# Splitting the four fullest experts of a mixture-of-experts loop into two pairs with 64 token slots a pass

**Profile.** How to read it: one execution, slowest core, us unless ns; L and a number is a source line. 1 busy time by engine, 2 the same in 40 slices (tenths; PEclk the granted TensorE clock), 3 DMA queues, 4 the chain that set the end, 5 groups by cost and what they waited for, 6 DMA issues and landing times.

```text
span 2085.4 us, 34142 instructions
## 1 busy us (share of the span) xinstructions
PE 1908.7 (92%) x12885; PEld 1505.6 (72%) x12889; DVE 962.0 (46%) x1942; ACT 729.3 (35%) x1154; POOL 702.0 (34%) x552
## 2 busy tenths in 40 slices
PE   7989999999999999999998988885799999889966
PEld 6778989988888999987776874432478678644424
DVE  6462436634652446613765364331348653643322
ACT  5655444335555344332233221221132232222212
POOL 6457747885676647860002100000000030000000
PEclk9999999999999999999999999997899999999988
DMA  7335435553335345535321077899734202677993
GB/s 240 102 101 163 141 121 183 189 194 122 125 119 183 120 144 191 187 126 184 122 81 61 2 302 286 328 418 421 291 137 162 74 28 111 259 324 318 387 420 141
DMA packets 172759, 396.75 MB, mean 190 GB/s; under 512 B 20271, under 2 KB 114882, under 8 KB 147782
## 3 DMA queue, kind: packets, MB, share of 16 engines
q1 hardware_dynamic: 169302, 390.20, 50.8%
q0 software_dynamic: 3312, 4.55, 0.7%
HBM read 398.96 MB, written 3.28 MB: 193 GB/s over the span
## 4 chain that ended last, share of the span: by engine, by line
PE 73%; DMA 8%; DVE 6%; SPq 4%; ACT 3%; DVEq 2%; issue 2%; ACTq 1%; POOL 0%; POOLq 0%
PE ps L1046 11%; PE ps L1047 11%; PE ps L1048 10%; PE ps L1371 9%; PE ps L1764 6%; DMA weight_ring<-in_w 5%; SPq L953 3%; PE ps L1786 2%; PE ps L1544 2%; DVEq L2313 2%; PE ps L1133 1%; PE ps L1207 1%; DMA last_pair<-in_w 1%; PE ps L1618 1%; PE ps L1143 1%
## 5 line engine op out<-in xcount | busy, mean ns | idle before, releaser
L2263 POOL TENSOR_TENSOR weight_ring<-weight_ring 128x512 fp32r<-128x512 f32 x460 | 629.3, 1401 | 292.1 <-ACT weight_ring L1861 274.5
L1046 PE MATMUL ps<-weight_ring 128*128 128x256 f32 (+1 forms) x1648 | 497.9, 302 | 8.3 <-DVE acts L2387 5.3
L1047 PE MATMUL ps<-acts,weight_ring 128*128 128x256 f32 x1216 | 344.1, 283 | 0.0
L1048 PE MATMUL ps<-weight_ring 128*128 128x256 f32 x1216 | 341.4, 281 | 0.0
L1046 PEld LDWEIGHTS ps<-weight_ring 128*128 128x128 f32 x1648 | 312.4, 190 | 27.9 <-issue 18.2
L1861 ACT ACTIVATE weight_ring<-weight_ring 128x2048 fp32r<-128x2048 f32 x126 | 238.5, 1910 | 136.7 <-PE ps L1048 129.3
L1047 PEld LDWEIGHTS ps<-acts,weight_ring 128*128 128x128 f32 x1216 | 231.2, 190 | 1.7 <-issue 1.4
L1048 PEld LDWEIGHTS ps<-weight_ring 128*128 128x128 f32 x1216 | 232.2, 191 | 0.0
L1371 PE MATMUL ps<-acts,weight_ring 128*128 128x272 f32 x896 | 213.6, 397 | 1.4 <-ACTq L2210 1.4
L1371 PEld LDWEIGHTS ps<-acts,weight_ring 128*128 128x128 f32 x896 | 171.2, 192 | 39.5 <-issue 2.4
L2291 POOL CAST row_of<-slot_token 128x1 uint32 (+1 forms) x23 | 4.2, 184 | 549.8 <-DVE slot_token L2962 549.8
(11 more groups left out here) (501 smaller groups left out, 3542.2 us busy)
## 6 DMA issues: line engine op xcount, KB each, us to landing
weight_ring<-in_w SPq DMA_DIRECT2D x112, 1024.0 KB, 18.9
weight_ring<-in_w_gate_up SPq DMA_DIRECT2D x44, 1024.0 KB, 5.1
weight_ring<-in_w_in SPq DMA_DIRECT2D x16, 2048.0 KB, 8.9
acts<-in_w SPq DMA_DIRECT2D x32, 1024.0 KB, 23.0
weight_ring<-in_w_down SPq DMA_DIRECT2D x22, 1024.0 KB, 4.9
weight_ring<-in_x_wkv SPq DMA_DIRECT2D x16, 1024.0 KB, 5.3
spare<-in_w SPq DMA_DIRECT2D x16, 1024.0 KB, 26.1
h_area<-in_w SPq DMA_DIRECT2D x16, 1024.0 KB, 25.4
```

Source lines behind the costliest of these rows:

```text
L1046: nc.tensor.matmul(o, wh, xh, start=start, stop=False)
L1047: nc.tensor.matmul(o, wh, xr, start=False, stop=False)
L1048: return nc.tensor.matmul(o, wr, xh, start=False, stop=stop)
L2263: nc.gpsimd.tensor_tensor(r12(w), w, r12(high[:, n % HIGH, part]).bitcast(F32), ALU.subtract).then_inc(rest_ready, 1)
```

**Old kernel.**

| | before |
|---|---|
| time, median of 3 (lowest to highest) | 2090.48 us (2078.68 to 2090.94) |
| profiled execution | 2087.53 us, span 2085.4 us |
| granted TensorE clock, mean | 0.964 |
| TensorE busy | 1908.7 us (92%) |
| VectorE busy | 962.0 us (46%), 1942 instructions |
| DMA | 396.75 MB, mean 190 GB/s |
| expert loop, layer 0 | 10 passes, first gate activation at 1279.38 us, last at 1485.61 us |
| expert loop, layer 1 | 11 passes, first at 1840.84 us, last at 2050.84 us |

**Task.**

```python
def hier_moe(h, w_grp, b_grp, w_rtr, b_rtr, w1, w3, w2):
    t = h.reshape(-1, d)                                   # 272 x 1024
    grp_prob = jax.nn.softmax((t @ w_grp).astype(F32) + b_grp, axis=-1)
    g_prob, g_sel = lax.top_k(grp_prob, 1)
    ...
    e_prob, e_sel = lax.top_k(jax.nn.softmax(in_grp, axis=-1), 2)
    gate = g_prob * e_prob / jnp.sum(e_prob, -1, keepdims=True)
    expert_id = g_sel * 8 + e_sel
    combine = jnp.sum(jax.nn.one_hot(expert_id, 32) * gate[..., None], axis=1)
    hid = jax.nn.silu(jnp.einsum('td,edf->tef', t, w1)) * jnp.einsum('td,edf->tef', t, w3)
    y = jnp.einsum('tef,efd->td', hid * combine[..., None], w2)   # w1, w3: 1024 x 256, w2: 256 x 1024
```

**Change tried.** The 24 sorted experts now form seven groups: two pairs and five groups of four. A pair gives each of its two experts two of the four 32-slot blocks of a pass, so 64 tokens a pass, and has six loads in place of twelve. The third and fourth fullest are group 2, the fullest two are group 5. Loads are numbered through a list of all items, and the rule that load n waits for the owner of load n - 22 stays. The bookkeeping ahead of the loop and in each pass is widened to nine groups.

```diff
+        FIRST_OF = (0, 4, FIXED + 2, FIXED + 4, FIXED + 8, FIXED, FIXED + 12, FIXED + 16, FIXED + 20)
+        WIDE = (2, 5)
+        SIZES = [2 if g in WIDE else 4 for g in range(9)]
+        ITEMS = [(g, m) for g in range(9) for m in range(3 * SIZES[g])]
         def expert_slot(g, m):
-            return (12 * g + m) % XS
+            return ITEMS.index((g, m)) % XS
...
+                    for i in range(XS, len(ITEMS)):
+                        g, m = ITEMS[i]
+                        g0, m0 = ITEMS[i - XS]
...
+                        if m0 < 2 * SIZES[g0] and (g0, "up") not in waited:
+                            last = sp.value_load(steps[0:1, l, g0 + 11:g0 + 12], min_val=0, max_val=1000)
+                            sp.wait_ge(loop_full[UP], up_use(last, l, 1))
...
+                        expert_load(g, m, experts)
...
                 def expert_step(s, g):
+                    same = 4 // SIZES[g]
...
-                                                    expert_weights(g, 2 * j, 2)...
+                                                    expert_weights(g, 2 * (j // same), 2)...
...
-                for g in range(8):
+                for g in range(9):
...
-                nc.vector.tensor_scalar(group_max[:, FIXED // 4:8], sorted_keys.rearrange("p (g j) -> p g j", j=4)[:, :, 0], 1.0 / 32, None, ALU.mult)
+                for g in range(FIXED // 4, 9):
+                    first = FIRST_OF[g] - FIXED
+                    nc.vector.tensor_scalar(group_max[:, g:g + 1], sorted_keys[:, first:first + 1], SIZES[g] / 128, None, ALU.mult)
...
                 def select_ordered(s):
+                    nc.vector.scalar_tensor_tensor(out=rank_shift..., scalar=pass_at[:, bass.ds(s, 1)], in1=wide_at..., op0=ALU.add, op1=ALU.mult)
+                    settle()
+                    nc.vector.tensor_tensor(rank4, rank4, rank_shift.unsqueeze(1).broadcast_to([P, 3, 4]), ALU.subtract)
...
                 nc.vector.drain().then_inc(order_ready, 1)
+                for g in range(FIXED // 4, 9):
+                    first = FIRST_OF[g] - FIXED
+                    same = 4 // SIZES[g]
+                    nc.vector.tensor_copy(order[:, 4 * g:4 * g + 4]..., sorted_experts[:, first:first + SIZES[g]]...)
+                nc.vector.tensor_scalar(wide_at[:, :], group_at[:, :], float(WIDE[0]), None, ALU.is_equal)
+                settle()
+                nc.vector.scalar_tensor_tensor(out=wide_at[:, :], in0=group_at[:, :], scalar=float(WIDE[1]), in1=wide_at[:, :], ...)
                 slots_out(start + 1, up_use(start, l, 0))
```

More of the change, by code:

```diff
@@ L46 @@
 PATTERNS = ((128, 1), (512, 4), (2048, 16))
-MAX_STEPS = DEPTH * (8 + 2 * S2 // 32) + 3
+MAX_STEPS = DEPTH * (9 + 2 * S2 // 32) + 3
 NO_TOKEN = 512.0
@@ L230, in build @@
         rank = sb("rank", [P, 3, NE], stack=second)
[L231 to L235, removed]
+        starts = sb("starts", [P, 10], stack=second)
+        steps = sb("steps", [P, DEPTH, 20], I32, stack=second)
         tok = sb("tok", [P, 4, 16], stack=second)
@@ L245, in build @@
         logits = sb("logits", [P, 3, 36], stack=second)
+        counts_area = logits[:, :, :].rearrange("p n c -> p (n c)")
+        group_max, passes, spans = (counts_area[:, at:at + 9] for at in (0, 9, 18))
+        over_edge = counts_area[:, 27:27 + 72].rearrange("p (g e) -> p g e", g=9)
+        over_group = counts_area[:, 27:27 + 81].rearrange("p (g h) -> p g h", g=9)
         grp8 = sb("grp8", [P, 3, 8], stack=second)
@@ L282, in build @@
         step_group = sb("step_group", [P, MAX_STEPS], I32, stack=second)
-        spans = sb("spans", [P, 8], stack=second)
+        wide_at = sb("wide_at", [P, MAX_STEPS], stack=second)
         group_at = sb("group_at", [P, MAX_STEPS], stack=second)
@@ L289, in build @@
         e_silu, e_hid = e_pair[:, 0:DE], e_pair[:, DE:2 * DE]
-        up_to = e_out[:, 0:64].rearrange("p (g h) -> p g h", g=8)
+        up_to = e_out[:, 0:81].rearrange("p (g h) -> p g h", g=9)
         FIXED = 8
-        order, order_i = gains[:, 0:NE], gains[:, NE:2 * NE].bitcast(I32)
-        keys, sorted_keys = (gains[:, at:at + NE - FIXED] for at in (2 * NE, 3 * NE - FIXED))
+        order, order_i = gains[:, 0:36], gains[:, 36:60].bitcast(I32)
+        sorted_keys, sorted_experts = gains[:, 60:84], gains[:, 84:108]
+        keys = maskA[:, P + 32:P + 56]
         of_step = tab1[:, O1["rot1"][0]:O1["rot1"][0] + 4 * NE].rearrange("p (j e) -> p j e", j=4)
@@ L296, in build @@
         of_tokens = maskA[:, P:P + 12 * NE].rearrange("p (n j e) -> p n j e", n=3, j=4)
+        rank_shift = tok[:, :, :].rearrange("p a c -> p (a c)")[:, 12:16]
         rank4 = tok[:, :, :].rearrange("p a c -> p (a c)")[:, 0:12].rearrange("p (n j) -> p n j", n=3)
-        started = e_pair[:, 0:MAX_STEPS * 8].rearrange("p (s g) -> p s g", g=8)
+        started = e_pair[:, 0:MAX_STEPS * 9].rearrange("p (s g) -> p s g", g=9)
         e_rest = z_gate[:, :, :].rearrange("p h t -> p (h t)")[:, 0:DM]
@@ L330, in expert_count @@
         def expert_count(l, g, m):
-            return 32 * (l * len(range(expert_slot(g, m), 96, XS)) + (12 * g + m) // XS + 1)
+            return 32 * (l * len(range(expert_slot(g, m), len(ITEMS), XS)) + ITEMS.index((g, m)) // XS + 1)
         meta_rows = z_gate[:, :, :].rearrange("p h t -> p (h t)")[0:META, 0:DM]
@@ L946, in expert_load @@
                     def expert_load(g, m, experts=None):
-                        name, j = (("w1_2", "w3_2")[m % 2], m // 2) if m < 8 else ("w2_2", m - 8)
+                        ups = 2 * SIZES[g]
+                        name, j = (("w1_2", "w3_2")[m % 2], m // 2) if m < ups else ("w2_2", m - ups)
                         if experts is None:
@@ L976, in _ @@
                     expert_load(1, 0)
[L977 to L994, removed]
@@ new lines, in _ @@
+                    waited, experts = set(), None
+                    for i in range(XS, len(ITEMS)):
+                        g, m = ITEMS[i]
+                        g0, m0 = ITEMS[i - XS]
+                        if not waited:
+                            sp.wait_ge(steps_ready, l + 1)
+                        if g >= FIXED // 4 and m == 0:
+                            if g == FIXED // 4:
+                                sp.wait_ge(order_ready, l + 1)
+                            at = FIRST_OF[g] - FIXED
+                            experts = [sp.value_load(order_i[0:1, at + j:at + j + 1], min_val=0, max_val=NE - 1) for j in range(SIZES[g])]
+                        if m0 < 2 * SIZES[g0] and (g0, "up") not in waited:
+                            last = sp.value_load(steps[0:1, l, g0 + 11:g0 + 12], min_val=0, max_val=1000)
+                            sp.wait_ge(loop_full[UP], up_use(last, l, 1))
+                            waited.add((g0, "up"))
+                        elif m0 >= 2 * SIZES[g0] and (g0, "down") not in waited:
+                            end = sp.value_load(steps[0:1, l, g0 + 1:g0 + 2], min_val=1, max_val=1000)
+                            sp.wait_ge(loop_full[ROWS[1]], row_use(end, l, 0))
+                            waited.add((g0, "down"))
+                        expert_load(g, m, experts)
@@ L1724, in _ @@
                     pe.wait_ge(free[b], loop_entry[l][b])
-                start = 0 if l == 0 else pe.value_load(steps[0:1, 0, 8:9], min_val=1, max_val=MAX_STEPS // 2)
+                start = 0 if l == 0 else pe.value_load(steps[0:1, 0, 9:10], min_val=1, max_val=MAX_STEPS // 2)
                 def begin_l(b, before):
@@ L1765, in expert_step @@
                                                     x_g[:, k, 32 * j:32 * j + 32],
-                                                    expert_weights(g, 2 * j, 2).rearrange("p (a k n) -> p k a n", a=2, k=KT)[:, k],
+                                                    expert_weights(g, 2 * (j // same), 2).rearrange("p (a k n) -> p k a n", a=2, k=KT)[:, k],
                                                     start=(k == 0), stop=(k == KT - 1))
@@ L1777, in expert_step @@
                     turn_rows(1, row_use(s, l, 0))
-                    for m in (8, 10):
+                    for m in range(2 * SIZES[g], 3 * SIZES[g], 2):
                         pe.wait_ge(expert_in[pair_of(g, m)], expert_count(l, g, m))
@@ L1786, in expert_step @@
                                 last = nc.tensor.matmul(ps[32 * j:32 * j + 32, b, :], e_hidT[:, f, 32 * j:32 * j + 32],
-                                                        expert_weights(g, 8 + j)[:, at:at + 512], start=(f == 0), stop=(f == 1))
+                                                        expert_weights(g, 2 * SIZES[g] + j // same)[:, at:at + 512], start=(f == 0), stop=(f == 1))
                         last.then_inc(loop_full[b], 1)
@@ L1807, in expert_step @@
                     add_out(4).then_inc(y_done, 1)
-                for g in range(8):
+                for g in range(9):
                     lo = pe.value_load(steps[0:1, l, g:g + 1], min_val=0, max_val=MAX_STEPS - 1)
```

(68 more changed lines are left out.)

**Forecast.** It took the expert loops to be bound by the weight-load stream, near 30 us a group at about 420 GB/s. Start 2090.5, less 26 us of holes, plus 4 us setup gave 2068; it predicted 2067 us, range 2052 to 2083.

**After the run.** Run time went down by 1.2%.

The changed kernel takes 2061.19 us (median of 4 runs, 2060.23 to 2061.61) against 2086.14 us for the kernel before (the three runs of the first table and a fourth of 2081.79 us: 2078.68 to 2090.94): ratio 0.9883, 95% interval 0.9847 to 0.9919. The profiled execution took 2061.34 us, with a span of 2058.9 us and a mean granted clock of 0.968.

The account below looks back on a forecast made before the run.

Parts of the forecast that it names:

- the time that the load stream lost: Repeated passes of group 2 and later in layer 1: DMA holes of 10.5, 11.6 and 4 us, together 26, almost all returning.
- The 4 us: Later in layer 1: load-stream time lost, 101 x 0.04 = 4 us, counted in the 26 us expected back.
- the number of passes would stay: Expert loops: probably no pass removed; three passes of 32 become one of the lesser pair and two of the fullest.
- the two passes in the middle: Middle of the expert loop: the fullest pair's two passes come when TensorE would otherwise wait for loads; no separate size.
- the setup: Ahead of each loop: some nine small VectorE operations a layer, at most 4.5 us, taken as 2 us a layer.
- The two operations that were added in each pass: Each pass: two operations more, falling beside the up products; no time was added for them.
- The other side: Third fullest expert over 64 tokens in both layers: two more 17 us passes, holes only move, setup shows, about 2096 us.

**Why the prediction was right.**

**Main cause.** In both expert loops the end is set by the stream of weight loads, and the kernel before stopped that stream. Its group of the four fullest experts kept twelve of the 22 places through three passes of 17 us, and the load queue waited up to 33.2 us in layer 0 for the last of them. In stretches of 35 us there the DMA share was 0.70 and 0.67. With the four split into two pairs of six loads, the share over the whole loops rose from 0.95 and 0.92 to 1.00 and 0.99, and the loops, from the first gate activation to the last (one marks each pass), from 206.2 and 210.0 us down to 195.3 and 194.45 us. Together that is 26.5 us, the whole difference of the profiled spans (2085.4 and 2058.9 us); by the medians of the runs the gain is 24.95 us.

**That the stream and not TensorE is the limit** is shown by the kernel before with every sorted group held to one pass (tokens past the 32nd of an expert left out, loads unchanged). It drops two and three passes of 17 us, 34 and 51 us, and its loops take 194.1 and 193.1 us, 1.2 and 1.3 us less than what the changed kernel needs for all its passes. Nor does TensorE's clock explain the gain: the granted clock in the one-pass kernel's loops was 0.82, a mean between the levels of 1.2 and 2.4 GHz, and 0.90 and 0.95 in the changed kernel's, for nearly the same time.

**That the split brings most of the gain, and the place the rest in one layer,** is shown from two sides. With the four fullest still together but run in the middle of the loop, the hole moved there (11.2 and 11.4 us) and the kernel took 2082.26 us, ratio 0.9997 (0.9985 to 1.0009). With the split kept and the two pairs swapped, the fullest early, layer 0 took 195.1 us, the whole gain, and layer 1 took 201.1 us, 6.7 us more than in the changed kernel's order. The two loops then still keep 20.0 of the 26.5 us. The split changed two things at once, the places that a group holds (six in place of twelve) and the passes for which it holds them (one and two in place of three); no run tells these two apart.

**The forecast, point by point.** It summed the time that the load stream lost, from the DMA shares, to 10.5 us in layer 0 and 11.6 and 4 us in layer 1, 26 in all, and expected nearly all of it back: 10.9 and 15.6 us came back between the first and the last gate. The close match has some luck in it. The 4 us were the mean of a window of 101 us that reached to the end of the loop. Its losses are a hole where the fifth to eighth fullest run twice, 8 x 0.41 = 3.3 us, which did return, and the end, where no loads are left, 6 x 0.28 = 1.7 us, which is there after the change too. Before and then after (windows view, the last two columns DMA share and GB/s):

```profile
1949.00:1957.00 8.00, 7.17 (x64) 3.17 (x60) 1.17 (x2) 2.56 (x5) 0.00 (x0) 1.00 0.59 227
2044.00:2050.00 6.00, 6.00 (x48) 1.58 (x44) 0.00 (x0) 0.00 (x0) 0.00 (x0) 0.79 0.72 296
...
1938.00:2018.00 80.00, 60.87 (x486) 28.81 (x490) 24.75 (x67) 16.35 (x25) 4.76 (x8) 0.88 1.01 420
2018.00:2024.00 6.00, 6.00 (x52) 1.57 (x48) 0.00 (x0) 0.00 (x0) 0.00 (x0) 0.85 0.45 188
```

The forecast of 2067 us was 5.8 us above the measured 2061.19. Its sum is 2090.5 - 26 + 4 = 2068.5, which it wrote as 2068 and then, with no step for it, as 2067. It started from a median of three runs, 2090.48 us, that a fourth run brought down to 2086.14: 4.3 us of the miss are this start. That the number of passes would stay, three of 32 slots becoming one and two of 64, held: 10 and 11 in both. That the two passes in the middle fall where TensorE would wait anyway was less of a reason than the prediction made it. With the pairs swapped they cost nothing early in layer 0 either; in layer 1 the place saved a hole of 6.6 us, because the next group of four, which runs twice there, then starts and gives its places back one pass earlier.

**The term that was mis-sized** is the setup: some nine small VectorE operations ahead of each loop were taken at 2 us a layer, 4 in all, from the mean of 0.5 us of all VectorE operations. The trace has more of them and cheaper ones: VectorE runs 2014 - 1942 = 72 operations more, two in each of 21 passes and 15 in each layer's setup, of 0.14 to 0.22 us each and partly overlapped. TensorE's waits show the last link, how long the loop's first up products waited for VectorE (us, times, longest), before in layers 0 and 1:

```profile
PE ps L1764 <- DVEq L2964: 0.4, 1, 0.4
...
PE ps L1764 <- DVEq L2964: 0.5, 1, 0.5
```

after:

```profile
PE ps L1776 <- DVEq L2976: 0.8, 1, 0.8
...
PE ps L1776 <- DVEq L2976: 1.4, 1, 1.4
```

and with the two pairs swapped, where the setup is the same:

```profile
PE ps L1776 <- DVEq L2976: 0.4, 1, 0.4
...
PE ps L1776 <- DVEq L2976: 0.5, 1, 0.5
```

So 0.4 + 0.9 = 1.3 us at this link in the changed kernel, and nothing with the pairs swapped: as far as this link shows, the setup cost less than the 4 us, and no cost clear of the scatter. The first gate of layer 0 came 0.66 us later, less than the 2.6 us by which it differs between the changed kernel and the one with its pairs swapped, whose setup is the same (1280.04 and 1282.66 us). The two operations that were added in each pass lie off the path, as was forecast. VectorE's timeline in layer 0 after:

```profile
1309.94 0.21 DVE L3045 SCALAR_TENSOR_TENSOR tok<-tables,pass_at,wide_at 128x4 f32<-128x4 f32 x1
1310.22 0.17 DVE L3049 TENSOR_TENSOR tok<-tok 128x12 f32<-128x12 f32 x1
...
1315.58 0.48 DVE L3090 SCALAR_TENSOR_TENSOR score<-score,slot_gate,ps 128x256 f32<-128x256 f32 x1 [3.56 <-ACT score L2251]
```

They take 0.38 us, and VectorE then still waits 3.56 us for the gate activation.

**The other side** that was named was a third fullest expert with over 64 tokens in both layers, at about 2096 us. It did not occur with these inputs (the lesser pair ran once in each layer) and wasn't tried. Its 2096 us are the start and the setup, 2090.5 + 4 = 2094.5, and 1.5 us that no figure accounts for; the two further passes of 17 us that it names have no term in it. The one-pass run bears out in kind that a pass need not cost its 17 us: with 34 and 51 us of passes left out, the loops became 12.1 and 16.9 us shorter than before.

The Trainium skill (page Perfetto Trace Analysis, section Optimization Strategy) says that repeating gaps on the engine that should be saturated can mean too little room in SBUF or PSUM for the next tile. Here the engine was the DMA stream and the gaps were few, one in layer 0 and two in layer 1, but their cause was of this kind: all 22 places were held. The room stayed as it was, and holding fewer places for fewer passes closed the gaps.

**What to carry to other kernels.**

Where late passes come as far apart as their loads take, look for holes in the DMA share, and ask which owner keeps its places at that moment, how many, and for how many passes. Let work that repeats hold few places for few passes, and order it so that the next owner of many places isn't delayed; moving it without shrinking what it holds moved the hole here (11.2 and 11.4 us after, 10.5 and 11.6 us before). To learn what a loop can gain, leave out the repeats and keep the loads: that run's time is an estimate of the floor, and here the change came within 1.2 and 1.3 us of it in the two layers.

**What the runs showed of the hardware that was not expected.**

With nearly all bytes on one load queue in transfers of 1 MB, DMA kept 409 to 413 GB/s over whole loops of 193 to 195 us in the changed kernel and in the one with a single pass a group, and about 421 GB/s in stretches of 35 us, with TensorE, VectorE and ScalarE at work beside it. The Trainium skill (page DMA: Bandwidth & Descriptors, section Where 436 GB/s comes from) gives 435 GB/s as the ceiling of the fabric and says that for transfers between HBM and SBUF the HBM side, about 358 GB/s, binds; it gets the 358 as half of a stack's 716 GB/s, and calls 425 GB/s, its own measurement of a 16 MB transfer, near the fabric's rate. The trace of this program, which runs on one core, agrees with the last: 421 GB/s is close under the ceiling and above the 358, which did not bind here.

A lower granted clock of TensorE did not lengthen these loops: with the repeats left out the engine had less to do and waited more for loads, the granted clock in the loops was 0.82, and the loops were 1.2 and 1.3 us shorter than the changed kernel's at 0.90 and 0.95.
